# Maxima spread one step later in windowed attention, and Strassen pairs for linear attention's keys and queries

**Trace summary.** One profiled execution on the slowest core, in us unless ns is written; L12 is line 12 of the kernel. 1 busy time (PEld: TensorE's weight loads), 2 busy tenths in 40 slices (PEclk: granted clock), 3 DMA queues, 4 the chain that ended last, 5 costly groups with the idle time before them and its releaser, 6 DMA issues.

```text
span 3146.6 us, 27668 instructions
## 1 busy us (share of the span) xinstructions
PE 3012.3 (96%) x11326; PEld 1542.4 (49%) x11326; DVE 1468.0 (47%) x1848; ACT 766.2 (24%) x933; POOL 596.9 (19%) x394
## 2 busy tenths in 40 slices
PE   7998999988899999999999999999999999999997
PEld 4564445644455444446755355454444444444443
DVE  4636985427655777736754220146344333430001
ACT  4115772024400211125631031122012222210000
POOL 0003873003500222227321000000112122210000
PEclk9999999998999999999999999999999999999998
DMA  6001001100052201115121001000211111111111
GB/s 223 30 27 40 1 1 41 57 26 1 1 185 83 107 27 52 49 35 125 43 76 42 27 27 41 27 27 27 94 40 40 41 54 40 40 73 68 37 37 54
DMA packets 41070, 162.42 MB, mean 52 GB/s; under 512 B 5264, under 2 KB 5776, under 8 KB 36720
## 3 DMA queue, kind: packets, MB, share of 16 engines
q1 hardware_dynamic: 34704, 143.18, 13.1%
q0 software_dynamic: 6240, 17.47, 2.3%
HBM read 148.04 MB, written 15.20 MB: 52 GB/s over the span
## 4 chain that ended last, share of the span: by engine, by line
PE 88%; DVE 8%; ACT 2%; issue 1%; DMA 1%; SPq 0%; POOL 0%; DVEq 0%; ACTq 0%
PE ps L810 29%; PE ps L803 19%; PE ps L1493 10%; PE ps L1379 4%; PE ps L1332 3%; PE ps L1266 2%; PE ps L1086 2%; PE ps L1121 2%; PE ps L998 2%; PE ps L1013 2%; PE ps L1027 2%; PE ps L906 1%; PE ps L932 1%; DVE arena L2111 1%; PE ps L834 1%
## 5 line engine op out<-in xcount | busy, mean ns | idle before, releaser
L803 PE MATMUL ps<-arena 128*128 128x512 f32 (+1 forms) x1536 | 588.7, 545 | 14.2 <-ACT arena L1545 10.9
L803 PEld LDWEIGHTS ps<-arena 128*128 128x128 f32 x1536 | 293.3, 192 | 301.3 <-issue 290.9
L810 PE MATMUL ps<-arena 128*128 128x512 f32 x936 | 411.3, 593 | 3.2 <-DVE arena L2313 1.6
L810 PE MATMUL ps<-x_lat,arena 128*128 128x512 f32 x688 | 303.9, 593 | 0.0
L810 PEld LDWEIGHTS ps<-arena 128*128 128x128 f32 x936 | 178.0, 190 | 226.8 <-issue 223.5
L1493 PE MATMUL ps<-arena 128*128 128x512 f32 x616 | 264.5, 592 | 0.0
L810 PEld LDWEIGHTS ps<-x_lat,arena 128*128 128x128 f32 x688 | 131.0, 190 | 164.3 <-issue 164.3
L1493 PEld LDWEIGHTS ps<-arena 128*128 128x128 f32 x616 | 117.3, 190 | 147.1 <-issue 147.1
L2288 DVE SCALAR_TENSOR_TENSOR x_ctx<-arena,vectors,x_ctx 128x1024 f32<-128x1024 f32 x120 | 169.6, 1413 | 3.5
L1086 PE MATMUL ps<-arena 64*128 64x512 f32 x504 | 152.5, 687 | 17.0 <-DVE x_ctx L2111 5.5
L1528 ACT ACTIVATE arena<-x_lat 128x1024 f32<-128x1024 f32 x40 | 42.0, 1051 | 465.8 <-DVEq L2240 343.3
(11 more groups left out here) (286 smaller groups left out, 4133.1 us busy)
## 6 DMA issues: line engine op xcount, KB each, us to landing
arena<-in_wall SPq DMA_DIRECT2D x188, 512.0 KB, 3.8
arena<-in_wdown SPq DMA_DIRECT2D x7, 1408.0 KB, 6.0
x_lat<-in_xl_in SPq DMA_DIRECT2D x8, 1024.0 KB, 10.0
residual_store<-x_lat SPq DMA_DIRECT2D x8, 1024.0 KB, 6.9
x_lat<-residual_store SPq DMA_DIRECT2D x8, 1024.0 KB, 8.6
x_lat<-expanded_bias POOLq DMA_DIRECT2D x48, 160.0 KB, 3.6
arena<-expanded_bias POOLq DMA_DIRECT2D x32, 160.0 KB, 4.1
out<-x_lat SPq DMA_DIRECT2D x8, 512.0 KB, 3.0
```

The source lines that it names most:

```text
L803: mm = pe.matmul(ps[:, o + c:o + c + n], W[:, ring_of(g) % WSLOTS, k, :], rhs(k, c, n), start=(k == 0), stop=(k == KT - 1))
L810: mm = pe.matmul(ps[:, bank * BANK:(bank + 1) * BANK], weights[:, k, :], tokens[:, k, :], start=(start and k == 0), stop=(k == 3), skip_gr ...
```

**Starting point.**

- measured, median of 3: 3150.26 us
- the profiled execution: 3148.37 us
- its span: 3146.6 us
- TensorE matmul busy: 3012.3 us (96%)
- VectorE busy: 1468.0 us (47%)
- ScalarE busy: 766.2 us (24%)
- GpSimd busy: 596.9 us (19%)
- share of TensorE in the chain that ended last: 88%
- granted TensorE clock, 691 to 780 us (attention B): 0.82
- granted TensorE clock, 780 to 872 us (attention B): 0.93
- granted TensorE clock, 1807 to 1992 us (values, queries): 0.99 to 1.00

**Computes.**

```python
def gqa_attend(q, k, v, bias=None, sink=None):
    s = jnp.einsum("bqhgd,bkhd->bhgqk", q, k, preferred_element_type=jnp.float32) * ATTN_SCALE
    if bias is not None:
        s = s + bias
    ...
        p = jax.nn.softmax(jnp.concatenate([s, sink_col], axis=-1), axis=-1)[..., :-1]
    ...
    return jnp.einsum("bhgqk,bkhd->bqhgd", p.astype(v.dtype), v)
```

```python
def gla_mixer(h, w_in, w_gate2, b_gate, norm_w, w_out):
    ...
    proj = h @ w_in
    q, k, v, r, glr = jnp.split(proj, [hk, 2 * hk, 2 * hk + hv, 2 * hk + 2 * hv], axis=-1)
    q = q.reshape(b_, l_, GLA_HEADS, GLA_DK).astype(jnp.float32) * (GLA_DK ** -0.5)
    ...
    log_a = jax.nn.log_sigmoid((glr @ w_gate2 + b_gate).astype(jnp.float32)) / GLA_TAU
    ...
    g = jnp.cumsum(lac, axis=2)
    g_end = g[:, :, -1]
    k_dec = kc * jnp.exp(g_end[:, :, None] - g)

    def body(state, inp):
        q_c, kd_c, v_c, ge_c = inp
        state = state * jnp.exp(ge_c)[..., None] + jnp.einsum('bshk,bshv->bhkv', kd_c, v_c)
        o = jnp.einsum('bqhk,bhkv->bqhv', q_c, state)
        return state, o
    ...
    return o @ w_out
```

**Modification.** In attention B, a group's spread and all that hangs on it (subtraction, exponential, values) come one step later; attention A keeps its three steps. In linear attention, two key tiles or two query tiles become one pair: four quarter products of the usual kind and three with weight sums (made by GpSimd) and token sums (made by VectorE), seven in all. ScalarE copies the three stages of the shared bank out, and VectorE adds the other banks. The low-rank gate product comes first; transposes of the decayed keys of three heads move between the values, that of the last into the first query pair; the scale of the queries goes to the keys; the last product of the last query pair follows the first r product.

```diff
...
-PAIR0 = {"od": 0, "odO": OD_PAIRS, "glaO": OD_PAIRS + RES_PAIRS, "up": OD_PAIRS + 2 * RES_PAIRS}
-SUMS0 = {"od": 0, "odO": 4, "glaO": 8, "up": 12}
+PAIR0 = {"od": 0, "odO": OD_PAIRS, "gla": OD_PAIRS + RES_PAIRS, "glaO": OD_PAIRS + RES_PAIRS + 4,
+         "up": OD_PAIRS + 2 * RES_PAIRS + 4}
+SUMS0 = {"od": 0, "odO": 4, "gla": 8, "glaO": 12, "up": 16}
...
-    out += [("gla", "k", m) for m in range(4)] + [("gla", "glr", 0)]
+    out += [("gla", "glr", 0)]
     for m in range(4):
         out += [("gla", "z", m)] + [("gla", "v", 4 * m + i) for i in range(4)]
-    out += [("gla", "q", m) for m in range(4)]
...
-def group_plan(sizes):
+def group_plan(sizes, behind):
...
     for n, (g, j) in enumerate(items):
         steps[n]["F"] = n
-        at = max(at + 1, first[g + 1] + 3)
+        at = max(at + 1, first[g + 1] + behind)
         steps[at]["B"] = n
         steps[at + 2]["PV"] = n
...
-            items, first, plan = group_plan([len(gr["keys"]) for gr in groups])
+            items, first, plan = group_plan([len(gr["keys"]) for gr in groups], 3 if name == "A" else 4)
...
+        KQ_S = [RES_S, [XC[:, i * BANK:(i + 1) * BANK].rearrange("p (k m) -> p k m", k=4) for i in range(4)]]
+        KQ_T = [area(28672 + i * 2048, 2048).rearrange("p (k n) -> p k n", k=4) for i in range(4)]
+        KQ_IN = (HG[:, 0:4, 0:512], HG[:, 0:4, 512:LAT], HG[:, 4:8, 0:512], HG[:, 4:8, 512:LAT])
+        KQ_WALL = (0, 2, 12, 14)
+        GLR_PS = 6 * BANK
...
+            elif ph == "gla" and (i < 4 or 12 <= i < 16):
+                return u_u2, PAIR0["gla"] + (i // 2 if i < 4 else i // 2 - 4) + 1
...
+            pool.wait_ge(bias_ready, 5 * HEADS)
+            pool.dma_start(GSMALL_W, wglr).then_inc(small_in, 16)
+            pool.dma_start(GSMALL_2, wgate2).then_inc(small_in, 16)
             pool.memset(SMASK, 1.0).then_inc(pool_done, 1)
             pool.wait_ge(pool_done, 1)
             pool.memset(SMASK.rearrange("p (c s) -> p c s", s=CHUNK)[:, :, 0:1], 0.0).then_inc(pool_done, 1)
-            pool.wait_ge(bias_ready, 5 * HEADS)
-            pool.dma_start(GSMALL_W, wglr).then_inc(small_in, 16)
-            pool.dma_start(GSMALL_2, wgate2).then_inc(small_in, 16)
+
+            for j in range(4):
+                q, g = PAIR0["gla"] + j, GBASE["gla"] + KQ_WALL[j]
+                a1, a2 = [W[:, ring_of(g + x) % WSLOTS] for x in range(2)]
+                for x in range(2):
+                    r = ring_of(g + x)
+                    pool.wait_ge(w_in[r % WSLOTS], 16 * (r // WSLOTS + 1))
+                s1, s2, s3, s4 = KQ_S[j // 2]
+                if j == 2:
+                    pool.wait_ge(ps_ready, TINDEX[("gla", "z", 3)] + 1)
+                if j % 2:
+                    pool.wait_ge(u_u3, q)
+                pool.tensor_tensor(s1, a2[:, 0:4, :], a2[:, 4:8, :], ALU.add).then_inc(w_sums, 1)
+                pool.tensor_tensor(s3, a1[:, 0:4, :], a2[:, 0:4, :], ALU.subtract).then_inc(w_sums, 1)
+                pool.wait_ge(w_sums, 4 * q + 1)
+                pool.tensor_tensor(s2, s1, a1[:, 0:4, :], ALU.subtract).then_inc(w_sums, 1)
+                pool.wait_ge(w_sums, 4 * q + 3)
+                if j % 2:
+                    pool.wait_ge(u_c12, q)
+                pool.tensor_tensor(s4, a1[:, 4:8, :], s2, ALU.subtract).then_inc(w_sums, 1)
...
-            for m in range(4):
-                product(("gla", "k", m), g0 + m, hg, lat, (lambda k: (h_ready, 16 + k + 1)) if m == 0 else None)
+
+            h11, h12, h21, h22 = KQ_IN
+            kt1, kt2, kt3, kt4 = KQ_T
+
+            def kq_last_part(j):
+                q = PAIR0["gla"] + j
+                pe.wait_ge(c2_read, 2 * q + 1)
+                block_product(pair_banks(q)[2], KQ_S[j // 2][3], h22, False).then_inc(u_c12, 1)
+
+            def kq_product(j, between):
+                q, g = PAIR0["gla"] + j, g0 + KQ_WALL[j]
+                for x in range(2):
+                    wait_weight(g + x)
+                a1, a2 = [W[:, ring_of(g + x) % WSLOTS] for x in range(2)]
+                s1, s2, s3, s4 = KQ_S[j // 2]
+                b = pair_banks(q)
+                block_product(b[1], a1[:, 4:8, :], h21, True)
+                block_product(b[0], a1[:, 0:4, :], h11, True).then_inc(u_c11, 1)
+                between()
+                if j == 0:
+                    pe.wait_ge(h_sums, SUMS0["gla"] + 4)
+                block_product(b[3], a2[:, 4:8, :], kt4, True)
+                pe.wait_ge(u_copied, 3 * q + 1)
+                pe.wait_ge(w_sums, 4 * q + 4)
+                block_product(b[0], s2, kt2, False).then_inc(u_u2, 1)
+                block_product(b[2], s1, kt1, True)
+                pe.wait_ge(u_copied, 3 * q + 2)
+                block_product(b[0], s3, kt3, False).then_inc(u_u3, 1)
+
+            def key_transposes(h):
+                pe.wait_ge(kd_ready, h + 1)
+                if h:
+                    pe.wait_ge(kt_free, h)
+                for i in range(QT):
+                    mm = pe.transpose(ps[:, TB + i * P:TB + (i + 1) * P], GKT[:, h, i * P:(i + 1) * P], IDENT)
+                mm.then_inc(kt_ready, 1)
...
-            t, o = tile("gla", "glr")
+            t, _ = tile("gla", "glr")
             wait_slot(t)
             for k in range(KT):
+                pe.wait_ge(h_ready, 16 + k + 1)
                 for c, n in lat:
-                    mm = pe.matmul(ps[0:16, o + c:o + c + n], GSMALL_Wv[:, k, :], HG[:, k, c:c + n], start=(k == 0), stop=(k == KT - 1))
+                    mm = pe.matmul(ps[0:16, GLR_PS + c:GLR_PS + c + n], GSMALL_Wv[:, k, :], HG[:, k, c:c + n],
+                                   start=(k == 0), stop=(k == KT - 1))
             mm.then_inc(ps_ready, 1)
+            for s in range(2):
+                pe.wait_ge(ps_free[s], (t + 1 - s) // 2)
+            kq_product(0, lambda: None)
             pe.wait_ge(glr_ready, 1)
+            kq_product(1, lambda: kq_last_part(0))
+            q0 = PAIR0["gla"]
+            pe.wait_ge(c11_read, q0 + 1)
+            pe.wait_ge(c12_read, q0 + 1)
+            pe.wait_ge(c2_read, 2 * q0 + 2)
+            pe.wait_ge(u_copied, 3 * q0 + 3)
             for m in range(4):
                 t, o = tile("gla", "z", m)
                 wait_slot(t)
                 for c, n in lat:
                     mm = pe.matmul(ps[:, o + c:o + c + n], GSMALL_2[:, m * P:(m + 1) * P], GLR[0:16, c:c + n], start=True, stop=True)
                 mm.then_inc(ps_ready, 1)
+                if m == 0:
+                    kq_last_part(1)
                 if m % 2 == 0:
                     for i in range(4):
                         wait_weight(g0 + 4 + 2 * m + i)
...
                         mm = pe.matmul(ps[:, o:o + 512], HG[:, k, i * P:(i + 1) * P], W[:, :, k, :],
                                        start=(k == 0), stop=(k == KT - 1))
                     mm.then_inc(ps_ready, 1)
-            for h in range(GH):
-                product(("gla", "q", h), g0 + 12 + h, hg, lat)
-                pe.wait_ge(kd_ready, h + 1)
-                if h:
-                    pe.wait_ge(kt_free, h)
-                for i in range(QT):
-                    mm = pe.transpose(ps[:, TB + i * P:TB + (i + 1) * P], GKT[:, h, i * P:(i + 1) * P], IDENT)
-                mm.then_inc(kt_ready, 1)
+                if m:
+                    key_transposes(m - 1)
 
             tn = TINDEX[("glaO", "res", 0)]
             for s in range(2):
                 pe.wait_ge(ps_free[s], (tn + 1 - s) // 2)
+            kq_product(2, lambda: key_transposes(3))
             pe.wait_ge(kt_free, GH)
+            kq_product(3, lambda: kq_last_part(2))
             pe.wait_ge(g_ready, G_BASE["gla_end"])
             steps = GH * NCH
 
...
                     mm = pe.matmul(ps[:, SSQ_PS + c:SSQ_PS + c + n], ONES, S01[:, 0, c:c + n], start=True, stop=True)
                 mm.then_inc(gn_ps, 1)
 
+            q3 = q0 + 3
+            pe.wait_ge(c11_read, q3)
+            pe.wait_ge(u_copied, 3 * q3)
+            r_product(0)
+            kq_last_part(3)
+            pe.wait_ge(c12_read, q3)
+            pe.wait_ge(c2_read, 2 * q3 + 2)
+            pe.wait_ge(u_copied, 3 * q3 + 3)
             kv(0)
             kv(1)
             for i in range(steps):
-                r_product(i)
+                if i:
+                    r_product(i)
+                if i == NCH:
+                    pe.wait_ge(c12_read, q3 + 1)
                 if i % 2 and i + 2 < steps:
                     kv(i + 1)
                     kv(i + 2)
...
             act.activation(NRS("n2"), ps[:, o:o + LAT], ACT.Copy).then_inc(ps_free[t % 2], 1)
 
 
-            for m in range(4):
-                evac(("gla", "k", m), GKT[:, m, :], LAT)
-            t, o = ready("gla", "glr")
-            act.activation(GLR[0:16, :], ps[0:16, o:o + LAT], ACT.Copy).then_inc(ps_free[t % 2], 1)
+            t, _ = ready("gla", "glr")
+            act.activation(GLR[0:16, :], ps[0:16, GLR_PS:GLR_PS + LAT], ACT.Copy).then_inc(ps_free[t % 2], 1)
```

(71 more changed lines are left out.)

**After the run.** The edit hardly moved the run time (-0.21%).

The changed kernel takes 3141.03 us, the median of 7 runs (3135.08 to 3147.89), beside 3148.12 us of the kernel before (7 runs, 3143.21 to 3151.70). The ratio is 0.9979 with a 95% interval of 0.9969 to 0.9988: 7.1 us less, where 18 were forecast. The profiled execution took 3138.44 us.

The account below looks back on a forecast made before the run. The prediction took TensorE to bound both changed places: 3150.3 us, less 14 in linear attention and 4 in the second even attention, gave about 3132 us, between 3117 and 3142.

Parts of the forecast that it names:

- Linear attention, forecast at -14 us: Linear attention: four Strassen pairs of key or query tiles drop four block products on TensorE, -13.7 us; waits gone, small new ones.
- Four block products of 3.43 us: Linear attention: each pair makes two tiles from seven block products in place of eight; four pairs save 13.7 us.
- the two waits of 1.1 and 1.6 us: Linear attention: TensorE's waits ahead of the gates (1.1 us) and for the last transposed keys (1.6 us) go.
- the first chunk output: Linear attention: a new wait of 1 to 2 us, as no product of the r gate stands ahead any more.
- the keys' last block product: Linear attention: a new wait of perhaps 1 us, where this product waits for its sums.
- Attention B, forecast at -4 us: Second even attention: spreading maxima one step later takes about 1 us from some six groups, less 2 us at the end.
- about 1 us from each of some six groups: Attention B: the spread one step later meets a step without mask and reduction, with the next scores issued before it.
- the 3.66 us for which TensorE stood ahead of the spread: Attention B: TensorE's wait for VectorE's last subtraction, behind mask, refill and maximum; the later spread was to shorten it.
- One more step at the end, forecast at 2 us: Attention B: the later spread adds one step at the end, costing 2 us of its gain.
- The strongest way to slower that was forecast: Attention B: ring entries free a step later, ScalarE's refill waits for GpSimd, 4 us in seven groups; end about 3164 us.

**Why the direction was right and the size was not.**

The forecast was 18 us less, 14 from linear attention and 4 from attention B; the kernel took 7.1 us less. The main cause of the small gain: spreading a group's maxima one step later left the denominator sums (8 small matmuls, 16 records, 1.95 to 3.58 us) on TensorE between the wait for the masked tile and the spread, and attention B became 10 to 12 us slower. With only the denominators moved one step earlier, and the spread still four steps behind, the kernel took 3131.5 us in place of 3141.0 (ratios to the kernel before of 0.9945 and 0.9979), and attention B 196.8 us in place of 211.65. That the change made the kernel faster at all is the pairs' doing: they outweighed the half that had the wrong sign.

- **Linear attention, forecast at -14 us: right.** Four block products of 3.43 us dropped out, and the two waits of 1.1 and 1.6 us (ahead of the gates and of the chunk loop) went with them. The new waits were 0.5 us at the first chunk output, forecast at 1 to 2, and 0.7 us ahead of a value tile; the keys' last block product, forecast to wait perhaps 1 us, did not wait at all. These terms come to 15.2 us less; the trace shows 15.95 us less up to the second product for the r gate. With the spread put back to three steps and the pairs kept, the kernel took 3128.8 us, 18.9 less than before; the interval of that ratio, 0.9922 to 0.9960, holds the 16 us of the trace.
- **Attention B, forecast at -4 us: wrong in its sign.** With the later spread as the only change the kernel before took 3159.9 us, 12.3 more. The step that failed was "about 1 us from each of some six groups": up to its last scores attention B did not take 6 us less but 5.0 us more (155.64 us before, 160.68 changed). It looked at the 3.66 us for which TensorE stood ahead of the spread, and saw that the next scores would now come first. It did not follow what those scores themselves wait for: the maximum of the masked tile, in the same chain of mask, refill and maximum on VectorE and ScalarE. TensorE's wait moved from the spread to these scores (3.66 us to 2.78 us). Before, values and denominators ran ahead of the wait, hidden behind VectorE; now they came behind it, and the spread behind them. The timeline of the kernel before has the values (L1121) and the denominators (L1140) ahead of the wait that ends with the spread at 792.05 us:

```profile
785.43 1.08 PE L1121 MATMUL ps<-arena 128*64 128x256 f32 x8
...
786.45 1.95 PE L1140 MATMUL ps<-consts,x_ctx 128*128 128x2 f32 x16
```

- **The chain shows the price.** In the changed kernel, from the masked tile's maximum on, TensorE's own work is the chain, from 793.06 to 806.00 us:

```profile
791.78 1.24 DVE arena L2235
...
793.06 1.93 PE ps L1117 x4
795.00 1.85 PE ps L1152 x8
796.85 1.88 PE ps L1171 x16
798.73 0.93 PE ps L1131 x8
799.66 1.56 PE ps L1117 x4
801.21 1.90 PE ps L1152 x8
803.12 1.26 PE ps L1117 x4
...
804.96 1.04 PE ps L1152 x8
```

These are scores (L1117), values (L1152), denominators (L1171), spread (L1131), scores and values again, 12.9 us in all, and 14.2 us from the start of the maximum. With the denominators a step earlier the same stretch takes 10.6 us in the group below: the chain runs over maxima and a subtraction of VectorE first, and TensorE has it for 5.8 us only, from the spread (L1132) at 789.66 to the end of the values at 795.48 us:

```profile
784.90 1.23 DVE arena L2236
...
787.17 1.22 DVE arena L2236
788.39 1.14 DVE arena L2219
...
789.66 1.06 PE ps L1132 x8
790.72 1.06 PE ps L1118 x4
791.78 1.01 PE ps L1153 x8
...
794.44 1.04 PE ps L1153 x8
```

In the next group of the same kernel TensorE was at a low clock (0.71 from 805.55 to 816.46 us, beside 0.74 in the changed kernel from 793.06 to 806.00 and 1.00 in the group above). There TensorE is the chain again, without the denominators, and the stretch takes 12.2 us, from 804.26 to 816.46 us:

```profile
804.26 1.24 DVE x_ctx L2236
...
805.55 2.08 PE ps L1118 x4
807.62 1.90 PE ps L1153 x8
809.53 1.90 PE ps L1132 x8
...
815.42 1.04 PE ps L1153 x8
```

That is 2.0 us less than the 14.2 at a like clock, about the 1.88 us of the denominators. It is one pair of groups out of two traces, not a test by itself.

- **One more step at the end, forecast at 2 us: 5.4 in the changed kernel.** From the last scores on, attention B took 45.54 us before and 50.97 us changed, 5.4 more. With the denominators earlier it took 47.46 us: 1.9 us more, with the extra step still there, so the other 3.5 us went with the place of the denominators too.
- **The strongest way to slower that was forecast, ScalarE's copies of scores into their ring of buffers waiting for GpSimd's sums, did not come about.** In attention B of the changed kernel no such wait is named (before: one of 0.7 us). The copies did come to wait for the ring, but for the values of TensorE: 22.1 us in seven times, none before. That isn't the price either: they waited nearly as long with the reciprocals earlier (8.1 us, attention B 212.37 us) as with the denominators earlier (7.1 us, attention B 196.82 us). The kernel with the denominators earlier has the same ring and the same late spread, and no loss against three steps is shown (3131.5 us beside 3128.8, with ratios to the kernel before of 0.9945 and 0.9941 and intervals that overlap).
- **The shared PSUM bank, the first suspect after the result, was not it.** This is the bank in which the spread of the reciprocals follows a later group's transposed maxima. Taking its 1.48 us waits out of three groups left attention B at 212.37 us; putting them into the kernel before left it at 196.82 us, where two other kernels with three steps showed 198.7 and 201.2 us. With the denominators earlier these waits are still there (6.7 us in five times), and attention B takes 196.8 us. The Trainium skill, Perfetto Trace Analysis, section Optimization Strategy, advises to find the gaps on the engine in question and to make what they wait for start sooner. Here the trace sets a limit to that: these gaps were found and removed, and attention B kept its length, while the waits ahead of the scores grew from 18.7 to 20.5 us.

What is open: how exactly the 3.8 us that a group's period fell (23.6 to 19.8 us) divide between the order of the work and the clock of TensorE. No run held one of them fixed. Two readings speak against the clock as the main part: the 2.0 us of the two groups at a like clock, and the kernel with the reciprocals a step earlier besides the denominators, which took 197.24 us in attention B at a granted clock of 0.87 over 672 to 846 us, where the changed kernel had 0.85 and the kernel with the denominators alone 0.91. Whether a late spread with the denominators in their old step is better than a spread three steps behind isn't shown either: the totals of the two agree within their intervals.

**What to carry to other kernels.**

In a software pipeline with a fixed order on each engine, moving one link by a step moves everything that is counted from it. Look for the next wait in program order, and see that the independent work stands ahead of it, where it hides, and not behind it, where it joins the chain. A wait in the table is not yet a price: three waits of 1.5 us could be taken out or put in here without a difference that shows, while the denominators, which in the changed kernel waited only once, for 0.9 us, cost the most.

**What the runs showed of the hardware.**

An idle wait of TensorE can cost more than its own length, as the clock can fall behind it. In the changed kernel it stood idle for 3.67 us before the scores at 768.50 us:

```profile
763.74 1.08 PE L1152 MATMUL ps<-x_lat,arena 128*64 128x256 f32 x8
768.50 1.26 PE L1117 MATMUL ps<-arena 64*128 64x512 f32 x4 [3.67 <-DVE x_ctx L2235]
769.69 1.97 PE L1152 MATMUL ps<-x_lat,arena 128*64 128x256 f32 x8
771.59 3.58 PE L1171 MATMUL ps<-consts,arena 128*128 128x2 f32 x16
...
776.90 2.08 PE L1117 MATMUL ps<-arena 64*128 64x512 f32 x4
...
780.25 1.13 PE L1117 MATMUL ps<-arena 64*128 64x512 f32 x4
```

The values took 1.97 us behind it and 1.08 us ahead of it, the scores 2.08 us and later 1.13 us, the denominators 3.58 us where the next group's took 1.95. These ratios, 1.82 to 1.84, are near the 2 of its levels, 2.4 and 1.2 GHz. The granted clock was 0.56 from 768.50 to 780.20 us and 1.00 from 780.25 to 789 us.

The Trainium skill, TensorE: Matmul & The Clock Gate, section HAM oscillation, tells of a loop in which TensorE waits for a DMA behind each short burst of matmuls and starts each burst at the low clock again. The trace agrees for the group above, where TensorE waits for VectorE, but for the first matmuls: the scores right behind the wait still took 1.26 us, and the low level shows from the values on. Not each wait here was followed by it: behind 3.19 us ahead of the scores at 709.37 us, scores took 1.13 us and values 1.08, at a granted clock of 1.00 from 709 to 714 us, while in the kernel with the denominators earlier scores took 2.08 us behind only 0.91 us (805.55 us). The length of the wait alone does not decide it; what does isn't shown.

The clock also differed between kernels at a place where their code is the same. The low-rank gate product behind the norm, 32 records, took 16.07 us at a granted clock of 0.86 in the profile of the changed kernel, 15.50 us at 0.89 in that with denominators and reciprocals earlier, and 13.89 us at 1.00 in that with the denominators alone. So single profiles can differ by some 2 us at one such place.
